# A two-layer mixer and expert kernel: the passage between the layers taken one tile of tokens at a time

## The chip, the cores and the metric

One core of one Trainium2 chip. The metric is the device time of one execution in microseconds (us); the time of a kernel is the median of its runs.

## The reference

Two layers work on 256 latent and 256 context tokens of width 1024. In each layer a normed and modulated input is projected by `w_in` to the parts of three token mixers (pooling u, attention q/k/v, a gated scan z/hq/gate); `w_out` follows, and a two-level router sends each token to 2 of 32 experts. The second layer gives no context output.

```python
for l in range(DEPTH):
    h  = modulate(x,   norm1_g[l], sh1,  sc1)        # rms_norm(t, g) * (1 + scale) + shift
    hc = modulate(ctx, norm1_g[l], csh1, csc1)
    mix, mixc = token_mixers(h @ w_in[l], hc @ w_in[l], ...)
    x = x + g1 * (mix @ w_out[l])
    h2 = modulate(x, norm2_g[l], sh2, sc2)
    if l < DEPTH - 1:
        ctx = ctx + cg1 * (mixc @ w_out[l])
        h2c = modulate(ctx, norm2_g[l], csh2, csc2)
        y = hier_moe(concat([h2, h2c]), ...)         # top 2 of 32 experts, weighted sum
        x   = x   + g2  * y[latent]
        ctx = ctx + cg2 * y[context]
    else:
        x = x + g2 * hier_moe(h2, ...)
```

## The kernel before

The 512 tokens are four tiles of 128 rows (0 and 1 context, 2 and 3 latent), and the residual `x` stays in SBUF in float32. Experts run one after another, their weights streamed through three slots, and their rows are scattered to `y_d` in DRAM; a slot of extra blocks follows for experts with more than 64 tokens. At the end of layer 0 the `w_in` weights of layer 1 are queued in six groups, then the four loads of `y_d` behind them in the same queue. ScalarE scales the first expert's rows, VectorE multiplies and adds the second's and applies the gain, GpSimd adds to `x`, and ScalarE sums the squares. When all four sums are there, VectorE norms the four tiles, TensorE transposes them by column blocks, and VectorE and ScalarE copy them, modulated, to `hT`. Only then do the projections start, u first, then keys/values and queries by tile, then z, hq and gate.

Of the kernel before, what the change touches and what calls it, by code (L numbers as in the profile page):

```python
# [16 lines left out]
ALU = mybir.AluOpType  # L17
ACT = mybir.ActivationFunctionType
AX = mybir.AxisListType.X

P = 128
DEPTH = 2
D = 1024
KT = D // P
# [3 lines left out]
NT = T // P  # L28
EPS = 1e-6
# [58 lines left out]

def in_groups(l):

    out = [("u", 0, "a"), ("u", 1, "a")]
    for t in range(NT):
        out.append(("kvh", t, "v"))
        if l == 0 or t >= 2:
            out.append(("q", t, "v"))
    out += [("z", i, "a") for i in range(4)]
    out += [("hq", 0, "a"), ("hq", 1, "a"), ("gate", 0, "a"), ("gate", 1, "a")]
    return out


def backbone(nc, x_in, c_in, ctx_in, cctx_in, norm1_g, norm2_g, ada_w, ada_b, w_in, w_out, pool_w,
             pool_scale, q_norm_g, k_norm_g, attn_sink, hgrn_lb, hgrn_norm_g, rg_w, rg_b, re_w, re_b,
             ew_gate, ew_up, ew_down, const_f, const_b, const_mask, const_cnt, out):
    with ExitStack() as ctx:
# [6 lines left out]
        def layered(name, total):  # L111
            return Layered(sem(name), total)
# [4 lines left out]
        x = sb("x", [P, NT, D])  # L117
# [5 lines left out]
        mod = sb("mod", [P, DEPTH, 6, KT, 2])  # L123
# [190 lines left out]
        s_dn = layered("s_dn", 32)  # L314
        s_y = layered("s_y", 32)
        s_c0 = layered("s_c0", 4)
        s_c1 = layered("s_c1", 4)
        s_x2 = layered("s_x2", 4)

        s_wgu = [layered(f"s_wgu{w}", 32 * n) for w, n in enumerate((11, 11, 10))]  # L320
# [56 lines left out]
        def _(sp):  # L377
# [30 lines left out]
            for l in range(DEPTH):  # L408
# [71 lines left out]

                sp.wait_ge(s_dn.h, s_dn.at(l, E))
                if l == 0:
                    for i in range(6):
                        load_win(1, i)
                sp.wait_ge(s_ov[l], 11 * n_ov + 1)
                for q in range(2):
# [1 line left out]
                for n, t in enumerate(QTL[l]):  # L488
                    sp.dma_start(yb[n], y_d[l].rearrange("(k t p two) n -> t p k (two n)", k=2, p=P, two=2)[t - T0[l] // P]
                                 ).then_inc(s_yl[n], 16)  # L490
                if l == 1:
                    for n in range(2):
                        sp.wait_ge(s_x2.h, s_x2.at(l, n + 1))
                        sp.dma_start(out[0, n * P:(n + 1) * P, :], x[:, 2 + n, :]).then_inc(s_out, 16)
                    sp.wait_ge(s_out, 32)

        @block.tensor
        def _(pe):
# [22 lines left out]
                    ins = nc.tensor.transpose(ps[:, 6 + i % 2, j * P:(j + 1) * P], adrow[i][:, j * P:(j + 1) * P], ident)  # L521
                ins.then_inc(s_adc, 1)

            def norm_T(l):

                pe.wait_ge(s_xn.h, s_xn.at(l, NT))
                for k in range(KT):
                    if k >= 4:
                        h = s_tra if k % 2 else s_trv
                        pe.wait_ge(h.h, h.at(l, k // 2 - 1))  # L530
                    for t in range(NT):
                        ins = nc.tensor.transpose(ps[:, k % 4, t * P:(t + 1) * P], tok[:, t, k * P:(k + 1) * P], ident)
                    ins.then_inc(s_tr.h, 1)
# [5 lines left out]

            for l in range(DEPTH):  # L540
                t0 = T0[l]
                norm_T(l)
                pe.wait_ge(s_trv.h, s_trv.at(l, KT // 2))
                pe.wait_ge(s_tra.h, s_tra.at(l, KT // 2))

                groups = in_groups(l)
                for n, (name, i, _) in enumerate(groups):
                    gi, off, w = WIN_AT[name]
                    if n >= 4:
                        e = groups[n - 4][2]  # L550
                        h = s_ipa if e == "a" else s_ipv
                        pe.wait_ge(h.h, h.at(l, count(l, n - 3, e)))
                    pe.wait_ge(s_win[gi], (l + 1) * 16 * len(WIN[gi][3]))
                    W = wt[:, off:off + KT * w].rearrange("p (k n) -> p k n", k=KT)
                    for k in range(KT):
                        if name in ("kvh", "q"):
                            ins = mm(ps[:, n % 4, :], hT[:, k, i * P:(i + 1) * P], W[:, k, :], start=(k == 0), stop=(k == KT - 1))  # L557
                        else:
                            a = 0 if name == "z" else t0
                            ins = mm(ps[:, n % 4, a:T], W[:, k, i * P:(i + 1) * P], hT[:, k, a:T], start=(k == 0), stop=(k == KT - 1))  # L560
                    ins.then_inc(s_ip.h, 1)
                    if l == 0 and n >= FIRST:
                        a, b = steps_after(n)
                        for t in range(a, b):
                            pe.wait_ge(s_adg[t % 3], 16 * (t // 3 + 1))
                            ada_step(1 + t // 8, t % 8, adring[t % 3])
                            if t % 8 == 1 and t >= 8:
                                ada_T(t // 8)
# [326 lines left out]
        def _(act):  # L895
# [40 lines left out]
            def square(l, t):  # L936
                if l == 1:
                    act.wait_ge(s_x2.h, s_x2.at(0, t + 1))
                if t:
                    act.wait_ge(s_ss.h, s_ss.at(l, t))  # L940
                A(ps[:, 2:4, :].rearrange("p a n -> p (a n)"), x[:, t, :], ACT.Square, accum_out=ss[:, t:t + 1]).then_inc(s_ss.h, 1)

            def norm_in(l):

                if l == 0:
                    act.wait_ge(s_x, 32)
                for t in range(NT) if l == 0 else (NT - 1,):
                    square(l, t)
                act.wait_ge(s_var.h, s_var.at(l, 1))
                A(rs[:, :], ss[:, :], ACT.Sqrt).then_inc(s_sq.h, 1)  # L950
# [19 lines left out]
            ada_rows(0)  # L970
            for l in range(DEPTH):
                t0 = T0[l]
                if l:
                    norm_in(l)
                norm_out(l)

                act.wait_ge(s_up0, l + 1)
                for n, (name, i, e) in enumerate(in_groups(l)):
# [182 lines left out]
                if l == 0:  # L1161
                    counts()

                for n, t in enumerate(QTL[l]):
                    act.wait_ge(s_yl[n], 16 * (l + 1))
                    A(yb[n][:, 0], yb[n][:, 0], ACT.Copy, scale=gw[:, t, 0:1]).then_inc(s_c0.h, 1)
                    if l == 0 and n:
                        square(1, n - 1)


        @block.vector
        def _(v):
# [60 lines left out]
            modulated_gain(0, A1, 1, 16).then_inc(s_mod.h, 1)  # L1233
            for l in range(DEPTH):
                t0 = T0[l]
                if l:
                    norm_in(l)
                norm_out(l)

                for n, (name, i, e) in enumerate(in_groups(l)):  # L1240
                    if e != "v":
# [387 lines left out]
                        v.wait_ge(s_ov[l], 11 * j + 8)  # L1629
                        evac_hT(s_ov[l])  # L1630

                for n, t in enumerate(QTL[l]):
                    v.wait_ge(s_yl[n], 16 * (l + 1))
                    y0, y1 = yb[n][:, 0], yb[n][:, 1]
                    v.wait_ge(s_c0.h, s_c0.at(l, n + 1))
                    link(V.scalar_tensor_tensor(out=y0, in0=y1, scalar=gw[:, t, 1:2], in1=y0, op0=ALU.mult, op1=ALU.add))
                    V.tensor_tensor(y0, y0, row[3][t // 2], ALU.mult).then_inc(s_c1.h, 1)


        @block.gpsimd  # L1640
        def _(g):
# [17 lines left out]
            for l in range(DEPTH):  # L1659
# [10 lines left out]

                G.memset(up, 0.0).then_inc(s_up0, 1)

                g.wait_ge(s_ipa.h, s_ipa.at(l, 2))
                N = 4 * PADL
                link(G.tensor_tensor(w2[:, 0:N - 1], up[:, 0:N - 1], up[:, 1:N], ALU.add))
                link(G.tensor_tensor(w4[:, 0:N - 3], w2[:, 0:N - 3], w2[:, 2:N - 1], ALU.add))
                g.wait_ge(s_lw if l else s_lwp, 16 * 12)
                U4 = up.rearrange("p (i s t) -> p i s t", i=2, s=2)
                dst = pooled[:].rearrange("p i (s t) -> p i s t", s=2)

                def group(gi, src, w):
                    r, i = 64 * (gi % 2), gi // 2
                    a = 8 - (w - 1) // 2
                    s = src.rearrange("p (i s t) -> p i s t", i=2, s=2)[r:r + 64, i, l:2, a:a + 256]
                    ic = icnt[r:r + 64, i, :].unsqueeze(1).to_broadcast([64, 2 - l, 256])
                    link(G.tensor_tensor(dst[r:r + 64, i, l:2], s, ic, ALU.mult))
                    return G.tensor_tensor(dst[r:r + 64, i, l:2], dst[r:r + 64, i, l:2], U4[r:r + 64, i, l:2, 8:264], ALU.subtract)
                link(group(0, w2, 2))
                link(group(1, w4, 4))
                link(G.tensor_tensor(w2[:, 0:N - 7], w4[:, 0:N - 7], w4[:, 4:N - 3], ALU.add))  # L1690
                link(group(2, w2, 8))
                link(G.tensor_tensor(w4[:, 0:N - 15], w2[:, 0:N - 15], w2[:, 8:N - 7], ALU.add))
                group(3, w4, 16).then_inc(s_pl.h, 1)
                g.wait_ge(s_pl.h, s_pl.at(l, 1))

                for t in range(NT):
                    h0 = 0 if l == 0 or t >= 2 else 8
                    nv = sum(1 for name, i, e in in_groups(l) if e == "v" and i <= t)
                    g.wait_ge(s_ipv.h, s_ipv.at(l, nv))
                    if t:  # L1700
                        g.wait_ge(s_qss.h, s_qss.at(l, t))
                    qk = tok[:, t, 0:640].rearrange("p (h d) -> p h d", h=10)
                    G.tensor_tensor(qtmp[:, h0:], qk[:, h0:], qk[:, h0:], ALU.mult).then_inc(s_qsq.h, 1)
                g.wait_ge(s_qsd.h, s_qsd.at(l, 2))
                for t in range(NT):
                    h0 = 0 if l == 0 or t >= 2 else 8
# [117 lines left out]
                        g.wait_ge(s_ovs[l], 16 * j + 16)  # L1824
                        G.tensor_tensor(junk[:], epsc[:], epsc[:], ALU.mult).then_inc(s_ov[l], 1)

                for n, t in enumerate(QTL[l]):
                    g.wait_ge(s_c1.h, s_c1.at(l, n + 1))
                    G.tensor_tensor(x[:, t, :], x[:, t, :], yb[n][:, 0], ALU.add).then_inc(s_x2.h, 1)

# [59 lines left out]
```

## Time and profile before

| | before |
|---|---|
| median of 3 runs (lowest to highest) | 1726.18 us (1722.63 to 1727.4) |
| profiled execution, its own time | 1724.41 us |
| profiled execution, span | 1722.6 us |
| busy: PE / DVE / ACT / POOL | 81% / 21% / 19% / 20% |
| HBM traffic over the span | 315 GB/s |

PE is TensorE's matmul stream, DVE VectorE, ACT ScalarE, POOL GpSimd, SP the engine that issues most of the transfers. The span is what the profiler saw between the first and last instruction; the time is measured from outside. L1637 means line 1637 of the kernel.

### The profile page before, as it was taken

Reading aid. Unit: us, or ns where it says so; the run is one execution under the profiler, and the core shown is the slowest. Engines: PE = TensorE matmul, PEld = TensorE weight load, DVE = VectorE, ACT = ScalarE, POOL = GpSimd, SP = SyncE. Lnnn points to the kernel's source line nnn. Section 1 sums busy time; section 2 is a strip of 40 time slices with the busy share of each in tenths; the row PEclk is TensorE's granted clock in tenths of the full one; section 3 lists DMA queues with packets and bytes.
Section 4 is the critical chain, followed back from the end, with each engine's and each line's share of the span. In section 5 each row is a group of like instructions: output and inputs, shape, how many; then the busy total and the mean of one; then the engine's idle time right before and its main releaser. Section 6 shows DMA issues by size and latency. Waiting matters only on the chain.

```text
span 1722.6 us, 17085 instructions
## 1 busy us (share of the span) xinstructions
PE 1396.9 (81%) x6192; PEld 604.5 (35%) x6192; DVE 353.1 (21%) x825; ACT 325.3 (19%) x614; POOL 350.4 (20%) x438
## 2 busy tenths in 40 slices
PE   3999978999888888787775299698888887888783
PEld 0433346545333332222222145454333332322231
DVE  1101456245101000000000502744300000000001
ACT  2101277311011111111110303541111111111111
POOL 2405145000211111111110234420112111111111
PEclk9999999998999999999998599898999999999996
DMA  9688720156899999999999200207899999999992
GB/s 328 250 309 327 267 98 3 49 220 264 313 419 419 419 419 420 420 421 420 420 420 344 110 0 0 98 26 319 342 418 418 418 420 420 419 419 420 419 377 89
DMA packets 96467, 521.20 MB, mean 303 GB/s; under 512 B 15452, under 2 KB 25944, under 8 KB 40352
## 3 DMA queue, kind: packets, MB, share of 16 engines
q1 hardware_dynamic: 80240, 500.19, 71.5%
q0 software_dynamic: 11984, 17.20, 3.0%
q10 hardware_dynamic: 4192, 3.11, 0.6%
q8 instruction: 35, 0.57, 0.1%
q14 instruction: 16, 0.13, 0.0%
HBM read 520.88 MB, written 21.30 MB: 315 GB/s over the span
## 4 chain that ended last, share of the span: by engine, by line
PE 48%; DMA 27%; SPq 9%; DVE 7%; ACT 6%; issue 2%; POOL 1%; ACTq 0%; POOLq 0%; DVEq 0%
DMA wt<-in_expert_w_up 15%; PE ps L827 15%; DMA ar<-in_expert_w_up 6%; PE ps L839 6%; SPq L383 6%; PE ps L560 6%; PE ps L557 5%; PE ps L743 5%; SPq L387 3%; DMA wt<-in_ada_w 3%; PE ps L511 2%; DMA ar<-in_expert_w_down 2%; PE ps L623 2%; PE ps L635 1%; ACT ar L1120 1%
## 5 line engine op out<-in xcount | busy, mean ns | idle before, releaser
L827 PE MATMUL ps<-wt,ar 128*64 128x512 f32 x1408 | 322.9, 612 | 40.9 <-DMA wt<-in_expert_w_up 39.5
L1594 DVE TENSOR_TENSOR ar<-ar,ps 64x256 f32<-64x256 f32 x65 | 27.5, 423 | 851.0 <-ACT ar L1120 851.0
L827 PEld LDWEIGHTS ps<-wt,ar 128*64 128x64 f32 x1408 | 110.1, 141 | 249.3 <-issue 220.3
L839 PE MATMUL ps<-wt,ar 128*64 128x512 f32 x704 | 172.5, 635 | 26.1 <-DVE ar L1598 26.1
L827 PE MATMUL ps<-ar 128*64 128x512 f32 x672 | 154.1, 612 | 31.9 <-DMA ar<-in_expert_w_up 24.4
L1771 POOL COPY idsc<-ids 128x1 uint32 (+1 forms) x64 | 11.8, 184 | 694.6 <-ACT ar L1117 694.6
L1120 ACT ACTIVATE ar<-ps 64x512 f32<-64x512 f32 x65 | 38.3, 589 | 505.2 <-PE ps L827 505.2
L560 PE MATMUL ps<-ar,wt 128*128 128x512 f32 (+1 forms) x320 | 119.5, 531 | 2.4 <-DVE ar L1225 2.4
L1117 ACT ACTIVATE ar<-ps 128x512 f32<-128x512 f32 x65 | 38.8, 597 | 353.6 <-PE ps L839 353.6
L827 PEld LDWEIGHTS ps<-ar 128*64 128x64 f32 x672 | 52.6, 141 | 132.0 <-issue 116.0
L557 PE MATMUL ps<-wt,ar 128*128 128x512 f32 x224 | 97.8, 594 | 0.0
L839 PE MATMUL ps<-ar 128*64 128x512 f32 x336 | 85.1, 653 | 11.6 <-DVE ar L1598 11.6
L839 PEld LDWEIGHTS ps<-wt,ar 128*64 128x64 f32 x704 | 51.4, 144 | 116.8 <-issue 99.8
L743 PE MATMUL ps<-wt,ar 128*128 128x512 f32 x192 | 85.7, 603 | 0.0
L1777 POOL DMA_INDIRECT y_d<-ar,idsc x65 | 66.8, 1027 | 80.0 <-POOL idsc L1771 55.7
L833 PE MATMUL ps<-cf,ar 128*128 128x128 f32 x130 | 32.8, 334 | 61.7 <-DVE ar L1595 61.7
L560 PEld LDWEIGHTS ps<-ar,wt 128*128 128x128 f32 x320 | 60.0, 190 | 60.8 <-issue 55.6
L1767 POOL DMA_INDIRECT ar<-h_d,idgc x66 | 69.2, 1049 | 57.0 <-POOL idgc L1761 54.7
L623 PE MATMUL ps<-wt 128*128 128x128 f32 x320 | 50.2, 298 | 21.8 <-ACT wt L1042 20.3
L557 PEld LDWEIGHTS ps<-wt,ar 128*128 128x128 f32 x224 | 42.1, 190 | 54.9 <-issue 54.9
L820 PEld LDWEIGHTS ps<-cf,ar 128*128 128x128 f32 x264 | 36.8, 209 | 56.8 <-issue 51.9
L743 PEld LDWEIGHTS ps<-wt,ar 128*128 128x128 f32 x192 | 36.7, 193 | 45.9 <-issue 45.8
(276 smaller groups left out, 1334.1 us busy)
## 6 DMA issues: line engine op xcount, KB each, us to landing
wt<-in_expert_w_gate SPq DMA_DIRECT2D x44, 2048.0 KB, 27.8
wt<-in_expert_w_up SPq DMA_DIRECT2D x44, 2048.0 KB, 34.2
wt<-in_expert_w_down SPq DMA_DIRECT2D x44, 2048.0 KB, 33.8
wt<-in_ada_w SPq DMA_DIRECT2D x42, 1024.0 KB, 6.9
ar<-in_expert_w_gate SPq DMA_DIRECT2D x21, 2048.0 KB, 28.8
ar<-in_expert_w_up SPq DMA_DIRECT2D x21, 2048.0 KB, 33.9
ar<-in_expert_w_down SPq DMA_DIRECT2D x21, 2048.0 KB, 33.9
wt<-in_w_in SPq DMA_DIRECT2D x10, 1024.0 KB, 15.8
```

The source lines that it names most:

```text
L383: sp.dma_start(place(q)[0][:, j * 4096:(j + 1) * 4096].rearrange("p (u r) -> p u r", u=2), one(w, l, e).rearrange("(u p j) n -> p u (j n)" ...
L387: sp.dma_start(place(q)[1].rearrange("p (u r) -> p u r", u=2), one(ew_down, l, e).rearrange("(u p c) n -> p u (c n)", u=2, c=2)).then_inc( ...
L557: ins = mm(ps[:, n % 4, :], hT[:, k, i * P:(i + 1) * P], W[:, k, :], start=(k == 0), stop=(k == KT - 1))
L560: ins = mm(ps[:, n % 4, a:T], W[:, k, i * P:(i + 1) * P], hT[:, k, a:T], start=(k == 0), stop=(k == KT - 1))
L623: ins = mm(ps[:, 6, j * P:(j + 1) * P], prob[i % 2][odd][:, j * P:(j + 1) * P], diag[:, i % 2, odd], start=True, stop=True)
L743: ins = mm(ps[:, 4 + m % 4, :], mixT[:, k, t * P:(t + 1) * P], wt[:, WOUT + k * D + hf * 512:WOUT + k * D + (hf + 1) * 512], start=(k == 0 ...
L827: ins = mm(ps[64 * u:64 * u + 64, q, :], hs[:, q, k % 4, 64 * (k // 4):64 * (k // 4) + 64], w[:, u * 4096 + k * 512:u * 4096 + (k + 1) * 5 ...
L839: ins = mm(ps[64 * u:64 * u + 64, 4 + q, :], hidT[:, 2 * (j % 2) + j // 2, :], w[:, j * D + u * 512:j * D + (u + 1) * 512], start=(j == 0) ...
L1117: A(ysb[:, q], ps[:, 4 + q, :], ACT.Copy).then_inc(s, 1)
L1120: A(sil[64:128, :], ps[0:64, q, :], ACT.Silu).then_inc(s, 1)
L1767: g.indirect_dma_start(xg[:, q], None, h2_d[l], bass.IndirectOffsetOnAxis(ap=idgc[:, q:q + 1], axis=0), bounds_check=rows - 1, oob_is_err= ...
L1777: g.indirect_dma_start(y_d[l], bass.IndirectOffsetOnAxis(ap=idsc[:, q:q + 1], axis=0), ysb[:, q], None, bounds_check=2 * rows - 1, oob_is_ ...
```

## The change

Three things change. The combination and the norm at the end of layer 0 are done by tile: VectorE now also adds to `x`, and each tile has its own root, its own norm, eight transposes into banks 4 to 7 and eight ScalarE copies into `hT`. The projections of layer 1 start with keys/values and queries, with the next tile's transposes put between them, and u comes behind them; GpSimd's squares of queries and keys go ahead of the pooling in layer 1. Of the `w_in` weights of layer 1 only keys/values and queries are queued ahead of the loads of `y_d`, the other four groups behind them. In layer 1 too the last add to `x` is VectorE's.

```diff
 def in_groups(l):
-    out = [("u", 0, "a"), ("u", 1, "a")]
+    pool = [("u", 0, "a"), ("u", 1, "a")]
+    out = pool if l == 0 else []
     for t in range(NT):
         out.append(("kvh", t, "v"))
         if l == 0 or t >= 2:
             out.append(("q", t, "v"))
+    if l:
+        out += pool
...
                 if l == 0:
-                    for i in range(6):
+                    for i in (1, 2):
                         load_win(1, i)
...
                     sp.dma_start(yb[n], y_d[l].rearrange("(k t p two) n -> t p k (two n)", k=2, p=P, two=2)[t - T0[l] // P]
                                  ).then_inc(s_yl[n], 16)
+                if l == 0:
+                    for i in (0, 3, 4, 5):
+                        load_win(1, i)
...
+            def tile_T(t):
+                pe.wait_ge(s_xn.h, s_xn.at(1, t + 1))
+                if t >= 2:
+                    pe.wait_ge(s_tra.h, s_tra.at(1, t - 1))
+                for k in range(KT):
+                    ins = nc.tensor.transpose(ps[:, 4 + 2 * (t % 2) + k // 4, (k % 4) * P:(k % 4 + 1) * P], tok[:, t, k * P:(k + 1) * P], ident)
+                ins.then_inc(s_tr.h, 1)
...
+                    if l and (name, i) in (("kvh", 1), ("kvh", 2), ("q", 2)):
+                        tile_T(i if name == "kvh" else 3)
+                    if l and name == "kvh":
+                        pe.wait_ge(s_tra.h, s_tra.at(1, i + 1))
...
             def square(l, t):
                 if l == 1:
                     act.wait_ge(s_x2.h, s_x2.at(0, t + 1))
+                    A(yb[t][:, 1], x[:, t, :], ACT.Square, accum_out=ss[:, t:t + 1]).then_inc(s_ss.h, 1)
+                    act.wait_ge(s_var.h, s_var.at(1, t + 1))
+                    A(rs[:, t:t + 1], ss[:, t:t + 1], ACT.Sqrt).then_inc(s_sq.h, 1)
+                    return
...
+            def tile_out(t):
+                if t == 0:
+                    act.wait_ge(s_mod.h, s_mod.at(1, 1))
+                act.wait_ge(s_tr.h, s_tr.at(1, t + 1))
+                for k in range(KT):
+                    ins = A(hT[:, k, t * P:(t + 1) * P], ps[:, 4 + 2 * (t % 2) + k // 4, (k % 4) * P:(k % 4 + 1) * P], ACT.Identity,
+                            scale=A1[:, 1, k, t // 2:t // 2 + 1], bias=mod[:, 1, 0, k, t // 2:t // 2 + 1])
+                ins.then_inc(s_tra.h, 1)
...
+                scaled(0)
+                scaled(1)
+                if l == 0:
+                    for t in range(NT):
+                        square(1, t)
+                        if t + 2 < NT:
+                            scaled(t + 2)
+                        tile_out(t)
...
+                def combine(n):
+                    t = QTL[l][n]
+                    y0, y1 = yb[n][:, 0], yb[n][:, 1]
                     v.wait_ge(s_yl[n], 16 * (l + 1))
-                    y0, y1 = yb[n][:, 0], yb[n][:, 1]
                     v.wait_ge(s_c0.h, s_c0.at(l, n + 1))
                     link(V.scalar_tensor_tensor(out=y0, in0=y1, scalar=gw[:, t, 1:2], in1=y0, op0=ALU.mult, op1=ALU.add))
-                    V.tensor_tensor(y0, y0, row[3][t // 2], ALU.mult).then_inc(s_c1.h, 1)
+                    link(V.tensor_tensor(y0, y0, row[3][t // 2], ALU.mult))
+                    V.tensor_tensor(x[:, t, :], x[:, t, :], y0, ALU.add).then_inc(s_x2.h, 1)
+                def tile_norm(t):
+                    v.wait_ge(s_ss.h, s_ss.at(1, t + 1))
+                    V.tensor_scalar(ss[:, t:t + 1], ss[:, t:t + 1], 1.0 / D, EPS, ALU.mult, ALU.add).then_inc(s_var.h, 1)
+                    v.wait_ge(s_sq.h, s_sq.at(1, t + 1))
+                    link(V.reciprocal(rs[:, t:t + 1], rs[:, t:t + 1]))
+                    V.tensor_scalar(tok[:, t, :], x[:, t, :], rs[:, t:t + 1], None, ALU.mult).then_inc(s_xn.h, 1)
+                combine(0)
+                combine(1)
+                if l == 0:
+                    tile_norm(0)
+                    combine(2)
+                    tile_norm(1)
+                    combine(3)
+                    tile_norm(2)
+                    tile_norm(3)
...
+                if l == 0:
+                    pooling()
+                    squares()
+                else:
+                    squares()
+                    pooling()
...
-                for n, t in enumerate(QTL[l]):
-                    g.wait_ge(s_c1.h, s_c1.at(l, n + 1))
-                    G.tensor_tensor(x[:, t, :], x[:, t, :], yb[n][:, 0], ALU.add).then_inc(s_x2.h, 1)
```

## Rows read from the trace of the kernel before

**Rows 1.** Chain of waits between the layers: start us, us, what was waited for.

```profile
949.03 5.61 DMA ar<-y_d
...
987.55 7.14 PE ps L560 x32
994.69 41.20 PE ps L557 x96
```

**Rows 2.** Timeline, same stretch: start us, us, engine, line, operation, [idle before <-releaser].

```profile
957.24 1.22 DVE L1637 TENSOR_TENSOR ar<-ar 128x1024 f32<-128x1024 f32 x1
...
958.54 3.42 POOL L1829 TENSOR_TENSOR x<-x,ar 128x1024 f32<-128x1024 f32 x1 [9.54 <-DVE ar L1637]
959.79 3.24 DVE L1637 TENSOR_TENSOR ar<-ar 128x1024 f32<-128x1024 f32 x1
...
980.50 5.84 PE L532 MATMUL ps<-cf,ar 128*128 128x128 f32 x32 [39.20 <-DVE ar L1217]
...
982.57 1.02 ACT L959 ACTIVATE ar<-ps,mod,A 128x256 f32<-128x256 f32 x2 [5.11 <-PE ps L532]
```

More of the change, by code:

```diff
@@ L316, in backbone @@
         s_c0 = layered("s_c0", 4)
-        s_c1 = layered("s_c1", 4)
         s_x2 = layered("s_x2", 4)
@@ L522, in ada_T, with norm_T @@
                 ins.then_inc(s_adc, 1)
-            def norm_T(l):
+            def tile_T(t):
[5 more added lines that the diff above has]
+                ins.then_inc(s_tr.h, 1)
+            def norm_T():
+                l = 0
                 pe.wait_ge(s_xn.h, s_xn.at(l, NT))
@@ L541, in _ @@
                 t0 = T0[l]
-                norm_T(l)
-                pe.wait_ge(s_trv.h, s_trv.at(l, KT // 2))
-                pe.wait_ge(s_tra.h, s_tra.at(l, KT // 2))
+                if l == 0:
+                    norm_T()
+                    pe.wait_ge(s_trv.h, s_trv.at(l, KT // 2))
+                    pe.wait_ge(s_tra.h, s_tra.at(l, KT // 2))
+                else:
+                    tile_T(0)
                 groups = in_groups(l)
@@ L972, in _ @@
                 t0 = T0[l]
-                if l:
-                    norm_in(l)
-                norm_out(l)
+                if l == 0:
+                    norm_out(l)
                 act.wait_ge(s_up0, l + 1)
@@ L1162, in _, with scaled @@
                     counts()
-                for n, t in enumerate(QTL[l]):
+                def scaled(n):
                     act.wait_ge(s_yl[n], 16 * (l + 1))
-                    A(yb[n][:, 0], yb[n][:, 0], ACT.Copy, scale=gw[:, t, 0:1]).then_inc(s_c0.h, 1)
-                    if l == 0 and n:
-                        square(1, n - 1)
+                    A(yb[n][:, 0], yb[n][:, 0], ACT.Copy, scale=gw[:, QTL[l][n], 0:1]).then_inc(s_c0.h, 1)
+                scaled(0)
[6 more added lines that the diff above has]
+                        tile_out(t)
         @block.vector
@@ L1235, in _ @@
                 t0 = T0[l]
-                if l:
-                    norm_in(l)
-                norm_out(l)
+                if l == 0:
+                    norm_out(l)
                 for n, (name, i, e) in enumerate(in_groups(l)):
@@ L1630, in _ @@
                         evac_hT(s_ov[l])
-                for n, t in enumerate(QTL[l]):
+                def combine(n):
+                    t = QTL[l][n]
+                    y0, y1 = yb[n][:, 0], yb[n][:, 1]
                     v.wait_ge(s_yl[n], 16 * (l + 1))
-                    y0, y1 = yb[n][:, 0], yb[n][:, 1]
                     v.wait_ge(s_c0.h, s_c0.at(l, n + 1))
                     link(V.scalar_tensor_tensor(out=y0, in0=y1, scalar=gw[:, t, 1:2], in1=y0, op0=ALU.mult, op1=ALU.add))
-                    V.tensor_tensor(y0, y0, row[3][t // 2], ALU.mult).then_inc(s_c1.h, 1)
+                    link(V.tensor_tensor(y0, y0, row[3][t // 2], ALU.mult))
[8 more added lines that the diff above has]
+                combine(1)
+                if l == 0:
+                    tile_norm(0)
[4 more added lines that the diff above has]
+                    tile_norm(3)
         @block.gpsimd
@@ L1671, in _ @@
                 G.memset(up, 0.0).then_inc(s_up0, 1)
[L1673 to L1703, printed above, removed]
+                def pooling():
+                    g.wait_ge(s_ipa.h, s_ipa.at(l, 2))
+                    N = 4 * PADL
+                    link(G.tensor_tensor(w2[:, 0:N - 1], up[:, 0:N - 1], up[:, 1:N], ALU.add))
+                    link(G.tensor_tensor(w4[:, 0:N - 3], w2[:, 0:N - 3], w2[:, 2:N - 1], ALU.add))
+                    g.wait_ge(s_lw if l else s_lwp, 16 * 12)
+                    U4 = up.rearrange("p (i s t) -> p i s t", i=2, s=2)
+                    dst = pooled[:].rearrange("p i (s t) -> p i s t", s=2)
+                    def group(gi, src, w):
+                        r, i = 64 * (gi % 2), gi // 2
+                        a = 8 - (w - 1) // 2
+                        s = src.rearrange("p (i s t) -> p i s t", i=2, s=2)[r:r + 64, i, l:2, a:a + 256]
+                        ic = icnt[r:r + 64, i, :].unsqueeze(1).to_broadcast([64, 2 - l, 256])
+                        link(G.tensor_tensor(dst[r:r + 64, i, l:2], s, ic, ALU.mult))
+                        return G.tensor_tensor(dst[r:r + 64, i, l:2], dst[r:r + 64, i, l:2], U4[r:r + 64, i, l:2, 8:264], ALU.subtract)
+                    link(group(0, w2, 2))
+                    link(group(1, w4, 4))
+                    link(G.tensor_tensor(w2[:, 0:N - 7], w4[:, 0:N - 7], w4[:, 4:N - 3], ALU.add))
+                    link(group(2, w2, 8))
+                    link(G.tensor_tensor(w4[:, 0:N - 15], w2[:, 0:N - 15], w2[:, 8:N - 7], ALU.add))
+                    group(3, w4, 16).then_inc(s_pl.h, 1)
+                    g.wait_ge(s_pl.h, s_pl.at(l, 1))
@@ new lines, in squares @@
+                def squares():
+                    for t in range(NT):
+                        h0 = 0 if l == 0 or t >= 2 else 8
+                        nv = sum(1 for name, i, e in in_groups(l) if e == "v" and i <= t)
+                        g.wait_ge(s_ipv.h, s_ipv.at(l, nv))
+                        if t:
+                            g.wait_ge(s_qss.h, s_qss.at(l, t))
+                        qk = tok[:, t, 0:640].rearrange("p (h d) -> p h d", h=10)
+                        G.tensor_tensor(qtmp[:, h0:], qk[:, h0:], qk[:, h0:], ALU.mult).then_inc(s_qsq.h, 1)
@@ L1704, in _ @@
+                if l == 0:
+                    pooling()
+                    squares()
+                else:
+                    squares()
+                    pooling()
                 g.wait_ge(s_qsd.h, s_qsd.at(l, 2))
@@ L1825, in _ @@
                         G.tensor_tensor(junk[:], epsc[:], epsc[:], ALU.mult).then_inc(s_ov[l], 1)
-                for n, t in enumerate(QTL[l]):
-                    g.wait_ge(s_c1.h, s_c1.at(l, n + 1))
-                    G.tensor_tensor(x[:, t, :], x[:, t, :], yb[n][:, 0], ALU.add).then_inc(s_x2.h, 1)
 def constants():
```

## The prediction

> The change acts between the layers. A serial chain bounds the kernel, from the landing of the expert outputs over the combination, the norm of all four tiles, transposes and projections [rows 1]. The first output lands at 954.64 us, the first projection starts 32.9 us later, and the z projections, whose gates carry the chain on, follow at 1035.9 us, after 7.14 + 41.20 us of matmuls.
>
> Now one tile starts the projections. From the landing: scaling 1.15, multiply-add 1.28, gain multiply 1.22 and add about 1.22 us; then VectorE combines tile 1 (3.7) before it normalizes tile 0 (about 1.3) [rows 2]. Eight transposes at 0.18 us are 1.5 us, ScalarE's eight copies, at an estimated 0.37 each from 0.51 for twice the columns, 3.0 us. So the first key projection starts near 968.9 us.
>
> From there TensorE has the same 48.3 us of projections, but also three more tiles of transposes (4.5), and twice waits for a tile's copies (3.0 each, with semaphores about 6.4): 59.2 us. The z projections start near 1027.5, about 8 us sooner. I give back about 2.5 us, an estimate: transposes after the idle stretch took 0.18 us, and the short first burst will leave part of the first projection slow. Another 2 us I give back because GpSimd's rotation of queries, now behind the pooling, meets VectorE's gate work; a VectorE multiply beside GpSimd took 3.24 instead of 1.22 us [rows 2].
>
> At the very end the add moves from GpSimd to VectorE too: the second tile saves the slow multiply and GpSimd's add, about 2 us. All else moves along, expert loads included, as they are released by this chain. Sum: -8 + 2.5 + 2 - 2 = -5.5 us.
>
> The strongest way to the other side: TensorE stays at half clock through the broken key projections, 6.9 us more for each of two, and GpSimd's late work delays the gates by 2 more: about 1729 us.
>
> I predict 1720.5 us, range 1714.5 to 1726; faster by over 0.3% 0.51, within 0.3% 0.41, slower 0.08.

## The result, and the profile after

The change made the kernel faster by about half a per cent.

| | before | after |
|---|---|---|
| median of 20 runs each (lowest to highest) | 1725.73 us (1719.39 to 1742.73) | 1719.52 us (1711.79 to 1725.11) |
| after over before, 95% interval | | 0.9955 (0.9937 to 0.9973) |
| profiled execution, its own time | 1724.41 us | 1714.18 us |
| profiled execution, span | 1722.6 us | 1712.4 us |

The two profiled executions lie 10.2 us apart, the ratio says 7.8 us (0.0045 x 1725.73; 4.7 to 10.9 by its interval). So the difference of spans isn't taken for the gain; stages are measured from one landmark in each trace, the issue of layer 0's last scatter to `y_d` (942.82 us before, 942.80 us after).

First the page of the kernel after (share of the span, instructions):

```profile
span 1712.4 us, 17109 instructions
...
PE 1403.6 (82%) x6192; PEld 607.3 (35%) x6192; DVE 353.0 (21%) x829; ACT 333.2 (19%) x641; POOL 332.7 (19%) x432
```

Chain of waits of the kernel after between the layers (start us, us, what was waited for); it answers to [rows 1]:

```profile
942.80 2.27 DMA y_d<-ar,idsc
945.43 5.70 DMA ar<-y_d
951.16 1.16 ACT ar L1202
...
960.47 0.77 DVE ar L1690
961.28 1.98 PE ps L535 x8
963.35 2.91 ACT ar L975 x8
966.39 9.45 PE ps L579 x16
...
976.75 2.91 ACT ar L975 x8
979.70 7.13 PE ps L579 x16
...
987.75 2.91 ACT ar L975 x8
990.70 8.83 PE ps L579 x16
...
1021.01 34.39 PE ps L582 x96
```

Three things are to be seen. The scatter landed after 2.27 us (5.84 before), so the loads of `y_d` were issued at 945.43 instead of 949.03 us [rows 1] and the first scaling began at 951.16 instead of 954.66 us. The first projection began 15.2 us after that, where 32.9 us lay between before. And of the first three key projections, all of the same size, the first and the third took 9.45 and 8.83 us, the second 7.13; TensorE's granted clock over the three was 0.75, 0.81 and 1.00, in the same order (full speed is 2.4 GHz, the low level, 0.50, is 1.2 GHz).

The timeline of the kernel after answers to [rows 2] (start us, us, engine, line, operation, [idle before <-releaser]): with no GpSimd beside it VectorE's multiply and add take 1.23 us each, and a tile's eight copies 2.90 us.

```profile
957.45 1.23 DVE L1681 TENSOR_TENSOR ar<-ar 128x1024 f32<-128x1024 f32 x1
958.71 1.23 DVE L1682 TENSOR_TENSOR x<-x,ar 128x1024 f32<-128x1024 f32 x1
...
963.35 2.90 ACT L975 ACTIVATE ar<-ps,mod,A 128x128 f32<-128x128 f32 x8 [2.07 <-PE ps L535]
```

Further on in the same timeline, GpSimd's rotation of queries meets VectorE's gate work:

```profile
1056.54 1.06 DVE L1309 TENSOR_SCALAR ar<-ar,omlb,lb 128x512 f32<-128x512 f32 x1 [18.65 <-ACT ar L1032]
...
1057.39 1.38 POOL L1793 TENSOR_TENSOR ar<-ar,cf 128x640 f32<-128x640 f32 x1
1057.51 1.54 DVE L1310 TENSOR_SCALAR ar<-ar,omlb 128x512 f32<-128x512 f32 x1
1058.85 1.60 POOL L1794 TENSOR_TENSOR ar<-ar,wt 128x640 f32<-128x640 f32 x1
1059.09 1.64 DVE L1309 TENSOR_SCALAR ar<-ar,omlb,lb 128x512 f32<-128x512 f32 x1
...
1063.12 1.23 DVE L1311 TENSOR_SCALAR ar<-ar 128x2048 f32<-128x2048 f32 x1
```

VectorE scales the gates with four pairs of operations. They took 6.58 us here (1056.54 to 1063.12). In the kernel before GpSimd was done by then and they took 3.92 us (timeline of before, VectorE):

```profile
1064.51 0.55 DVE L1267 TENSOR_SCALAR ar<-ar,omlb,lb 128x512 f32<-128x512 f32 x1 [18.65 <-ACT ar L997]
...
1068.43 1.23 DVE L1269 TENSOR_SCALAR ar<-ar 128x2048 f32<-128x2048 f32 x1
```

The end of the kernel, first before, then after: the last loads of `y_d` (`ar<-y_d`), the stores of the result (`out<-x`) and the last add.

```profile
1700.36 0.89 SPq L489 DMA_DIRECT2D ar<-y_d  x2
...
1713.30 3.85 SPq L494 DMA_DIRECT2D out<-x  x2
1714.44 2.33 POOL L1829 TENSOR_TENSOR x<-x,ar 128x1024 f32<-128x1024 f32 x1 [1.17 <-DVE ar L1637]
```

```profile
1694.90 0.89 SPq L491 DMA_DIRECT2D ar<-y_d  x2
...
1705.60 4.06 SPq L499 DMA_DIRECT2D out<-x  x2
...
1708.06 1.22 DVE L1682 TENSOR_TENSOR x<-x,ar 128x1024 f32<-128x1024 f32 x1
```

From the loads to the end of the last store's issue it took 16.8 us before (1700.36 to 1717.15) and 14.8 after (1694.90 to 1709.66). From there to the end of the span it took 5.4 us before and 2.7 after. The trace shows why: when its work is done, GpSimd ends the program with a drain, which lasted until 5.6 us after its last add before (1722.35 us, 3.3 us after the last packet of the store); in the kernel after GpSimd had no work there, its drain ran from 1695.84 to 1701.38 us, and the span ended 0.7 us after the store's last packet. In the profiled executions of all eight kernels below it is the same: the three that end with GpSimd's add take 5.4 us from the last issue to the end, the five that end with VectorE's 2.7.

### The profile page after: what moved, and what is told of

The parts are those of the page before. It is cut to its first block, busy times and chain, and to the rows that moved or that the text cites. A ratio compares the mean times of both kernels' runs of the same rounds, so it can differ in the third digit from the quotient of the medians.

```text
span 1712.4 us, 17109 instructions
## 1 busy us (share of the span) xinstructions
PE 1403.6 (82%) x6192; PEld 607.3 (35%) x6192; DVE 353.0 (21%) x829; ACT 333.2 (19%) x641; POOL 332.7 (19%) x432
## 4 chain that ended last, share of the span: by engine, by line
PE 49%; DMA 29%; DVE 6%; SPq 6%; ACT 6%; issue 2%; POOL 0%; ACTq 0%; POOLq 0%; DVEq 0%
DMA wt<-in_expert_w_up 19%; PE ps L849 16%; PE ps L861 6%; PE ps L579 6%; PE ps L582 5%; SPq L385 5%; PE ps L765 5%; DMA ar<-in_expert_w_up 4%; DMA wt<-in_ada_w 3%; PE ps L516 2%; DMA ar<-in_expert_w_down 2%; PE ps L645 2%; SPq L389 1%; PE ps L657 1%; ACT ar L1155 1%
## 5 line engine op out<-in xcount | busy, mean ns | idle before, releaser
L579 PE MATMUL ps<-wt,ar 128*128 128x512 f32 x224 | 102.6, 616 | 9.1 <-ACT ar L975 9.1
L765 PE MATMUL ps<-wt,ar 128*128 128x512 f32 x192 | 85.7, 603 | 0.0
L579 PEld LDWEIGHTS ps<-wt,ar 128*128 128x128 f32 x224 | 43.3, 197 | 65.9 <-issue 59.5
L645 PEld LDWEIGHTS ps<-wt 128*128 128x128 f32 x320 | 43.1, 207 | 30.9 <-ACT wt L1077 24.3
```

What stands on the lines that cost most here:

```text
L645: ins = mm(ps[:, 6, j * P:(j + 1) * P], prob[i % 2][odd][:, j * P:(j + 1) * P], diag[:, i % 2, odd], start=True, stop=True)
L765: ins = mm(ps[:, 4 + m % 4, :], mixT[:, k, t * P:(t + 1) * P], wt[:, WOUT + k * D + hf * 512:WOUT + k * D + (hf + 1) * 512], start=(k == 0 ...
```

## The experiments

Each ratio is against the kernel before on the same chip, with its 95% interval. Start of the first scaling, of the gate work and of the scans behind it (us) are counted from the issue of the last scatter in the same trace; "to the gather" is the time from the scans to the first gather of layer 1's experts. "Kept busy" means that unused matmuls were put into TensorE's waits.

| kernel | ratio | scaling | gates | scans | to the gather |
|---|---|---|---|---|---|
| before | 1 | 11.84 | 121.69 | 132.47 | 142.59 |
| the change | 0.9955 (0.9937 to 0.9973) | 8.36 | 113.74 | 127.18 | 144.44 |
| the change, all weights ahead | 1.0003 (0.998 to 1.0025) | 12.26 | 116.80 | 130.25 | 151.03 |
| before, queue order alone | 1.0003 (0.9974 to 1.0032) | 8.23 | 118.31 | 129.09 | 142.60 |
| the change, TensorE kept busy | 0.9937 (0.9917 to 0.9957) | 8.24 | 109.27 | 122.72 | 142.36 |
| the change, less rotation | one run, no interval | 8.16 | 113.60 | 124.38 | 151.15 |
| the change, kept busy in the attention | 0.9965 (0.995 to 0.9979) | 8.39 | 113.75 | 127.22 | 144.77 |
| before, kept busy in the attention | 1.0007 (0.9991 to 1.0023) | 11.60 | 121.54 | 132.32 | 145.67 |

### All weights ahead of the outputs

```diff
                 if l == 0:
-                    for i in (1, 2):
+                    for i in (1, 2, 0, 3, 4, 5):
                         load_win(1, i)
...
-                if l == 0:
-                    for i in (0, 3, 4, 5):
-                        load_win(1, i)
```

> The changed kernel with all six weight groups of layer 1 queued ahead of the expert outputs again, keys/values and queries first; everything else as changed. Theory A: the queue order gives part of the gain, since the last scatter of layer 0 lands behind the weights in flight. Then the scatter takes about 5.8 us again instead of 2.27, the first scaling starts near 954.6 instead of 951.2 us, all that follows moves by 3.5 us, and the time is about 3.5 us above the change's (about 1723). Rival B: the tile-by-tile path is the whole gain and the scatter's 2.27 us was chance. Then the first scaling stays near 951 or wanders from run to run, and the time stays that of the change within its noise.

Timeline of this kernel: the scatter is issued at 942.60 and seen at 948.33 us, by the first GpSimd operation behind it; the scaling follows at 954.86.

```profile
942.60 0.98 POOL L1847 DMA_INDIRECT y_d<-ar,idsc  x1 [23.48 <-ACT ar L1149]
...
948.33 0.19 POOL L1882 TENSOR_TENSOR junk<-epsc 128x1 f32<-128x1 f32 x1 [4.75 <-DMA y_d<-ar,idsc]
...
954.86 1.15 ACT L1199 ACTIVATE ar<-ar,gw 128x1024 f32<-128x1024 f32 x1 [13.13 <-DMA ar<-y_d]
```

The 3.9 us are back, as theory A has it, and the scans start 3.1 us later than in the change. By the ratio the time went up by more than the expected 3.5 us, to that of the kernel before (median of 12 1719.98 us, against 1721.56). In the profiled execution (1726.16 us) part of that is not the queue's doing: TensorE fell to half clock in the scan's readout, which is the last experiment's subject:

```profile
1141.39 1.16 PE L642 MATMUL ps<-wt 128*128 128x128 f32 x8 [0.95 <-ACT wt L1074]
1143.33 1.63 PE L642 MATMUL ps<-wt 128*128 128x128 f32 x8 [0.78 <-ACT wt L1067]
1144.89 0.69 PE L748 MATMUL ps<-wt,ar 128*64 128x128 f32 x2
1145.51 1.11 PE L751 MATMUL ps<-ar 64*64 64x128 f32 x4
...
1163.07 5.42 PE L762 MATMUL ps<-wt,ar 128*128 128x512 f32 x12
```

From the first of the last two attention waits to the output projection it took 21.7 us (1141.39 to 1163.07); before the change and after it took 14.1 us. How many of the timed runs had such a readout isn't shown.

### The queue order alone, on the kernel before

```diff
                 if l == 0:
-                    for i in range(6):
+                    for i in (1, 2):
                         load_win(1, i)
...
+                if l == 0:
+                    for i in (0, 3, 4, 5):
+                        load_win(1, i)
                 if l == 1:
```

> The kernel before with the queue order of the change alone: keys/values and queries ahead of the expert outputs, the other four groups behind them; combination, norm and projections as before. Theory A: the last scatter takes about 2.3 us, the first scaling starts near 951.2 and the first projection near 984 instead of 987.55 us, and the time falls by about 3.5 us to 1722, about half of the change's gain. Rival B: no more than 1 us of difference to the kernel before.

```profile
939.00 0.98 POOL L1780 DMA_INDIRECT y_d<-ar,idsc  x1 [21.55 <-ACT ar L1120]
941.42 0.19 POOL L1815 TENSOR_TENSOR junk<-epsc 128x1 f32<-128x1 f32 x1 [1.43 <-DMA y_d<-ar,idsc]
...
947.23 1.15 ACT L1169 ACTIVATE ar<-ar,gw 128x1024 f32<-128x1024 f32 x1 [9.10 <-DMA ar<-y_d]
```

The timeline of this kernel shows the scatter seen 2.42 us after its issue, the scaling 8.23 us after it, and nearly all of it lasts: the scans start 3.4 us earlier than before. The timed runs don't resolve it. The median is 2.9 us lower (1718.62 against 1721.56), but the runs spread from 1716.01 to 1735.64 us, and the ratio is 1.0003, with an interval that includes the 0.998 expected as well as no change at all.

### TensorE kept busy in the waits between the layers

```diff
+            def warm(n, bank):
+                for _ in range(n):
+                    mm(ps[:, bank, :], ident, cf[:, 0:512], start=True, stop=True)
             def tile_T(t):
+                if t == 0:
+                    warm(12, 7)
...
                     if l and name == "kvh":
+                        if i < 3:
+                            warm(3, (7, 4, 6)[i])
```

> The changed kernel with unused matmuls that fill TensorE's waits: twelve before the first tile's transposes and three between the transposes of tiles 0, 1 and 2 and their projections; they write banks that nobody reads. If the low granted clock after the waits is what made the first and third key projections 9.45 and 8.83 us long against 7.13 of the second, all three are 6.9 to 7.1 us, the first transposes take 1.1 instead of 1.97 us, and the z projections start about 5 us earlier; the time falls by 3 to 5 us below the change's. If something else slows them (copies into the same memory, the weights still arriving), the projections keep their 9 us and the time does not fall.

Timeline of this kernel, TensorE; L531 are the added matmuls, L541 the transposes, L587 the key projections:

```profile
960.05 13.31 PE L531 MATMUL ps<-cf 128*128 128x512 f32 x24 [7.39 <-issue]
973.19 1.04 PE L541 MATMUL ps<-cf,ar 128*128 128x128 f32 x8
...
977.29 7.13 PE L587 MATMUL ps<-wt,ar 128*128 128x512 f32 x16 [0.49 <-ACT ar L983]
...
988.30 7.13 PE L587 MATMUL ps<-wt,ar 128*128 128x512 f32 x16 [0.42 <-ACT ar L983]
...
999.30 7.13 PE L587 MATMUL ps<-wt,ar 128*128 128x512 f32 x16 [0.42 <-ACT ar L983]
```

All three projections take 7.13 us at a granted clock of 1.00, the first transposes 1.04 instead of 1.97, and the gate work starts 4.5 us earlier than in the change (109.27 against 113.74). So it was the clock. The median of 11 runs is 1709.59 us (1701.70 to 1721.49), against 1721.56 of the kernel before. The ratio is 0.9937 against the change's 0.9955, about 3 us lower; these were taken on different occasions and their intervals overlap, so the 4.5 us are the trace's. The profiled execution was the slowest of the 11 (1721.49 us): it reached the last scatter of layer 0 at 954.18 us, 11.4 us later than the change's.

The Trainium skill ("TensorE: Matmul & The Clock Gate", Part 1: The HAM clock gate) holds that "the default state is throttled, and activity releases the throttle"; these rows agree, with 7.13 us behind unused matmuls against 9.45 behind a wait.

### Less rotation on GpSimd

```diff
-                    if t < 2:
+                    if t < 2 or (l == 1 and t == 3):
                         ins.then_inc(s_qr.h, 1)
```

> The changed kernel without the rotation of tile 3's queries and keys in layer 1 (four GpSimd operations left out), so that GpSimd is done before VectorE's gate work begins. If the overlap of GpSimd's late rotation costs what the traces suggest, VectorE's gate work from the first scaling to the floor takes 3.9 us again instead of 6.6 and the scans start about 2.7 us earlier relative to the last z copy. If the 2.7 us come from elsewhere (the new order of the banks or the copies), the stretch stays 6.6 us.

This kernel leaves out the rotation of tile 3 in layer 1, so only the stages of its trace are of use.

Timeline of this kernel: GpSimd's last operation ends at 1055.18, and VectorE's gate pairs run from 1055.95 to 1059.86.

```profile
1054.72 0.46 POOL L1784 TENSOR_TENSOR ar<-ar,gain 128x128 f32<-128x128 f32 x1
...
1055.95 0.55 DVE L1309 TENSOR_SCALAR ar<-ar,omlb,lb 128x512 f32<-128x512 f32 x1 [18.65 <-ACT ar L1032]
...
1059.86 1.23 DVE L1311 TENSOR_SCALAR ar<-ar 128x2048 f32<-128x2048 f32 x1
```

That is 3.91 us, as before the change, against 6.58 in it. The overlap costs 2.67 us. It ran once (1719.45 us), and this run, too, had a readout at half clock, so its time says nothing.

### The pair with TensorE kept busy in the attention

The same edit in the changed kernel and in the kernel before:

```diff
                     if j == 4:
+                        if l:
+                            keep(10, 7)
                         pe.wait_ge(s_qtv.h, s_qtv.at(l, 1))
...
+                pe.wait_ge(s_e.h, s_e.at(l, 2 * (N - 1)))
+                keep(1, 0)
                 turn(*every[N - 1], 0)
+                keep(1, 0)
                 turn(*every[N - 1], 1)
+                keep(2, 0)
```

> The changed kernel with unused matmuls added later in the layers: ten behind the first query transposes of layer 1, where TensorE waits 11.3 us, one in each of the last two waits of the attention and two ahead of the scan's readout, in both layers. Theory A: in some executions the readout and the first output projection run at the low clock (small matmuls of 0.69 and 1.11 instead of 0.43 and 0.65 us, 6.6 us in all), and this is what spread the timed runs over more than 10 us and hid the parts' effects of 2 to 3.5 us. Then the readout stays at 0.43 and 0.65 us, the runs lie closer together, and this kernel is 6 to 8 us faster than the next one, the kernel before with the same matmuls. Rival B: the spread comes from elsewhere (transfers, layer 0). Then the runs spread as before.

> The kernel before with the same added matmuls in the same places, as the partner of the run above. The added matmuls lie in waits but for two of 0.86 us in each layer. Theory A: runs closer together than those of the kernel before, its median within 5 us of it, and 6 to 8 us above the changed kernel with the same matmuls, which is what the traces of the change add up to (3.5 from the queue order, about 2 from the path by tile, about 2 at the end). Rival B, that the change's measured gain came from a lucky share of runs at the full clock: with the same matmuls in both the difference shrinks to less than 4 us.

Timeline of the changed kernel with the edit, then of the kernel before with it (TensorE; the readout's small matmuls):

```profile
1141.12 0.43 PE L762 MATMUL ps<-wt,ar 128*64 128x128 f32 x2
1141.48 0.65 PE L765 MATMUL ps<-ar 64*64 64x128 f32 x4
```

```profile
1146.00 0.43 PE L740 MATMUL ps<-wt,ar 128*64 128x128 f32 x2
1146.36 0.65 PE L743 MATMUL ps<-ar 64*64 64x128 f32 x4
```

Both readouts are at the full clock; so they were in the profiled executions of the kernel before and of the change. The change with it took 1715.70 us (1711.21 to 1721.32), the kernel before with it 1724.65 (1720.36 to 1728.91), medians of 12 on the same chip: 8.95 us apart, and by the ratios 0.9965 / 1.0007 = 0.9958, or 7.2 us. The intervals of the two ratios don't overlap. So the change's gain is not a lucky share of runs; by the ratios it lies within theory A's 6 to 8 us, by the medians a little above. The runs lie closer together in the second kernel (8.5 us from lowest to highest, 12.4 for the 23 runs of the kernel before) and hardly in the first (10.1, against 13.3 for the 20 runs of the change). As 12 runs spread less than 20 by themselves, this doesn't show that the readout made the spread.

## Why the prediction was right, and which steps of it were off

The forecast was 1720.5 us, 5.5 us faster; measured were 1719.52 us and a ratio of 0.9955 (0.9937 to 0.9973), about 7.8 us. The direction and the likely size came out. Two terms were missing, both gains (the landing of the expert outputs, 3.5 us, and GpSimd's drain behind its last add, 2.7 us), and two costs were too small (TensorE's clock and GpSimd's rotation). That these partly cancelled is luck: the traces' stages add up to about 10 us, not 5.5.

**The main cause.** The passage between the layers is a serial chain, and the change shortens it at its head and in its middle, and shortens the same kind of chain at the kernel's end. Counted from the same landmark in both traces, the first expert output landed 3.5 us earlier, the path from there to the z projections became 4.5 us shorter and the gate work behind them 2.7 us longer. At the end of the kernel the time from the last loads of `y_d` to the issue of the last store fell from 16.8 to 14.8 us, and from there to the end of the span from 5.4 to 2.7 us. That is -3.5 - 4.5 + 2.7 - 2.0 - 2.7 = -10.0 us. The rest of the 10.2 us between the two profiled executions nearly cancels: the attention was 1.9 us longer after the change, as its first small matmuls ran at a granted clock of 0.50 instead of 1.00, and the experts of layer 1 took 2.0 us less. With the same unused matmuls put into the attention's waits of both kernels, the same stages add up to -3.2 - 4.6 + 2.7 - 5.0 = -10.1 us, and the timed runs lay 7.2 us apart by their ratios (medians 1724.65 and 1715.70 us). The timed gain of the change, 7.8 us with an interval of 4.7 to 10.9, allows for the traces' 10.0.

**The landing, taken as fixed: a missing term.** The prediction began its sum at the landing of the first output and left that at 954.64 us; the new queue order has no term in it. The output came at about 951.1. With all 9.4 MB of weights queued ahead, the last scatter of expert rows took 5.84 us, and the transfer engines were 92% busy meanwhile (297 GB/s); with 4.2 MB ahead they were 5% busy by then, it took 2.27, and the loads behind it went out 3.6 us sooner. The traces show it each way round: with all weights put ahead again in the changed kernel the first scaling came 12.3 instead of 8.4 us after the scatter's issue; with the new order alone in the old kernel 8.2 instead of 11.8. What was overlooked is that the scatter, started by another engine, shares the transfer engines with the weights. The Trainium skill says as much ("DMA: Bandwidth & Descriptors", Issuing engines are not separate DMA queues): transfers started by different engines run on the same 16 DMA engines and interleave; the scatter's 5.84 and 2.27 us agree.

**One tile starts the projections: right to 1 us.** The forecast was that the first tile alone, combined and normed, starts the projections 14.3 us after the landing; 15.3 were measured (951.13 to 966.39). The forecast start of the z projections, 1027.5 us, is 0.6 us less than its own terms (968.9 + 59.2 = 1028.1). They started at about 1027.9, but from a landing 3.5 us earlier; the path itself became 4.5 us shorter, against a forecast of 8 less 2.5 for the clock.

**The clock behind the waits: right in kind, too small.** The prediction gave back 2.5 us for TensorE's low clock, for the start alone. The first transposes cost 0.9 us more than those behind unused matmuls (1.97 against 1.04), the first key projection 2.3 (9.45 against 7.13) and the third, after another wait of 3 us, 1.7 (8.83): 4.9 us. The second, after a wait as long, kept the full clock. With TensorE kept busy through the waits all three projections took 7.13 us and the gate work started 4.5 us earlier. Against that the later transposes were cheaper than forecast, 1.04 us a tile instead of 1.5.

**GpSimd's late rotation: right in kind, 2.7 instead of 2 us.** The forecast was that GpSimd's rotation of queries, now later, slows VectorE's gate work. Three of VectorE's operations of 0.5 us took 1.06 to 1.64 us while GpSimd was rotating; without the rotation of one tile the stretch was 3.91 instead of 6.58 us. The Trainium skill ("SBUF — State Buffer", Who interferes with whom) states that VectorE in a two-port mode and GpSimd block each other for a whole instruction; the 1.54 and 1.64 us of VectorE beside 1.38 and 1.60 us of GpSimd agree.

**The add moved to VectorE at the end: right in kind, 4.7 instead of 2 us.** The forecast 2 us came, up to the issue of the last store (16.8 to 14.8 us). Behind it the forecast had nothing, and 2.7 us more came: GpSimd's closing drain lasts until 5.6 us after its last add, longer than the store takes to land, and with the add on VectorE it is over long before. Where only the queue order was changed and the last add stayed on GpSimd, the tail was 5.4 us as before.

**The way to the other side did not come.** The rival forecast of about 1729 us had two key projections, each behind a wait for a tile, at half clock throughout, 6.9 us more each; the two that were slow lost 2.3 and 1.7.

**What stays open.** In the timed runs the parts were not resolved. The queue order by itself in the old kernel gave a ratio of 1.0003 (0.9974 to 1.0032), where its stages would have it near 0.998; everything but the queue order gave 1.0003 (0.998 to 1.0025), where the stages, 3.1 of the change's 10.0 us lost again, would have it near 0.996, outside the interval. Runs of one kernel spread over 8.5 us and more, and the long ones have the lower mean granted clock: in the change's 20 runs the shortest, 1711.79 us, had 0.941 and the longest, 1725.11 us, 0.932. One source of that was seen: a readout at half clock, 7.6 us longer, in two of the six profiled executions without added matmuls in the attention and in neither of the two with them. That this explains the missing parts was not shown.

## What to carry to other kernels

When a chain starts with a small scatter or load, look at what bulk transfers lie ahead of it, from any engine: 5.2 MB of weights, none of them needed in the following 40 us, held back a scatter by 3.6 us. Breaking a batch into tiles buys an earlier start and may pay with a matrix engine at half clock behind a new wait, as two of three key projections did here; price both, or fill the waits with unused matmuls, which brought the next stage 4.5 us forward in the trace. When an engine's work is shifted, look at whom it now meets: a reordering on GpSimd cost VectorE 2.7 us. And look at which engine works last: with the last add moved off GpSimd, its closing drain no longer ended the kernel, which took off 2.7 us that nobody had counted on.

## What the runs showed of the hardware beyond that

TensorE fell to half clock in a stretch with waits of under a microsecond. In the changed kernel with all weights ahead of the expert outputs, the attention ran at the full clock (granted 1.00 in the ten microseconds from 1132.60), its last two waits were 0.95 and 0.78 us, and from about 1143 us the readout's small matmuls took 0.69 and 1.11 instead of 0.43 and 0.65 us; granted were 0.56 and 0.59 in the two stretches of 10 us from 1142.60. The same instructions after the same waits ran at the full clock in the profiled executions of the kernel before and of the change. So not only long idle stretches precede the lower level, and it varies from execution to execution.

GpSimd's closing drain took about 5.5 us behind its last work in all eight profiled executions. In the three whose last add was GpSimd's, it was the last thing to end, 2.7 us after all else.
